# Scan: the step size as a logarithm in the exponents, one diagonal product per head

**Trace summary.** One profiled execution on the slowest core, in us unless ns is written; L12 is line 12 of the kernel. 1 busy time (PEld: TensorE's weight loads), 2 busy tenths in 40 slices (PEclk: granted clock), 3 DMA queues, 4 the chain that ended last, 5 costly groups with the idle time before them and its releaser, 6 DMA issues. The chain is left out here.

```text
span 3287.8 us, 43629 instructions
## 1 busy us (share of the span) xinstructions
PE 3098.7 (94%) x16570; PEld 2628.7 (80%) x16570; DVE 2165.9 (66%) x3294; ACT 1181.9 (36%) x2273; POOL 1482.7 (45%) x1151
## 2 busy tenths in 40 slices
PE   4999989899999999999998999989899999999997
PEld 3798878788778888888886789878787778887886
DVE  8758977685676566635667467946776575555556
ACT  5267742361433222221113347732443322322113
POOL 0544222354434445446555464213454454555665
PEclk9999999999999999999999999999999999999999
DMA  8200042003122433425331200031022122224331
GB/s 329 97 1 1 1 144 73 15 27 128 58 77 75 148 124 124 138 86 205 125 114 45 90 1 1 1 129 33 17 87 83 66 102 77 77 94 156 97 96 64
DMA packets 96175, 280.13 MB, mean 85 GB/s; under 512 B 8416, under 2 KB 21856, under 8 KB 94560
## 3 DMA queue, kind: packets, MB, share of 16 engines
q1 hardware_dynamic: 91264, 257.42, 22.8%
q10 hardware_dynamic: 4704, 19.92, 1.5%
HBM read 224.89 MB, written 52.43 MB: 84 GB/s over the span
## 5 line engine op out<-in xcount | busy, mean ns | idle before, releaser
L3976 DVE SCALAR_TENSOR_TENSOR x_res<-ps,mod,x_res 128x512 f32<-128x512 f32 (+1 forms) x448 | 308.2, 689 | 234.8 <-PE ps L214 234.0
L3381 POOL TENSOR_TENSOR h_a_lo<-f_wraw,h_a_hi 128x512 fp32r<-128x512 f32 x126 | 183.1, 1469 | 390.7 <-ACT h_a_hi L3376 390.7
L212 PE MATMUL ps<-f_ahi,f_whi 128*128 128x512 f32 (+1 forms) x896 | 341.4, 381 | 11.2 <-DVE x_res L3976 8.4
L214 PE MATMUL ps<-f_ahi,f_wlo 128*128 128x512 f32 (+1 forms) x896 | 328.1, 366 | 0.0
L213 PE MATMUL ps<-f_alo,f_whi 128*128 128x512 f32 (+1 forms) x896 | 327.9, 366 | 0.0
L213 PE MATMUL ps<-h_lo,h_a_hi 128*128 128x512 f32 (+1 forms) x720 | 249.8, 347 | 0.0
L212 PE MATMUL ps<-h_hi,whic 128*128 128x512 f32 (+1 forms) x544 | 199.0, 366 | 15.0 <-DVE wloc L464 15.0
L212 PEld LDWEIGHTS ps<-f_ahi,f_whi 128*128 128x128 f32 x896 | 169.8, 189 | 51.7 <-DVE x_res L3976 12.3
L3732 POOL TENSOR_TENSOR f_alo<-f_gated,f_ahi 128x512 fp32r<-128x512 f32 (+1 forms) x95 | 120.1, 1281 | 180.6 <-ACT f_ahi L3922 180.5
L213 PE MATMUL ps<-h_lo,whic 128*128 128x512 f32 (+1 forms) x544 | 197.0, 362 | 0.0
L214 PE MATMUL ps<-h_hi,wloc 128*128 128x512 f32 (+1 forms) x544 | 196.7, 362 | 0.0
(11 more groups left out here) (395 smaller groups left out, 8988.1 us busy)
## 6 DMA issues: line engine op xcount, KB each, us to landing
f_wraw<-in_w_ffn SPq DMA_DIRECT2D x130, 512.0 KB, 4.5
ada_w<-in_w_ada SPq DMA_DIRECT2D x56, 512.0 KB, 6.0
h_hi_f<-in_w_ada SPq DMA_DIRECT2D x56, 512.0 KB, 4.0
o_wraw<-in_w_out SPq DMA_DIRECT2D x28, 512.0 KB, 3.6
act_spill<-f_gated SPq DMA_DIRECT2D x20, 640.0 KB, 3.3
wrawc<-in_w_in SPq DMA_DIRECT2D x24, 512.0 KB, 4.2
f_gated<-act_spill SPq DMA_DIRECT2D x19, 640.0 KB, 5.2
x_spill<-x_res ACTq DMA_DIRECT2D x16, 640.0 KB, 5.6
```

Source lines behind the costliest of these rows:

```text
L212: pe.matmul(out, w_hi, h_hi, start=first, stop=False)
L214: return pe.matmul(out, w_lo, h_hi, start=False, stop=last)
L3381: pool.tensor_tensor(self.flat(self.lo[f]), src, raw(self.flat(self.hi[f])), ALU.subtract) \
L3976: dve.scalar_tensor_tensor(out=x, in0=pl.bank(down_bank(i) + d % 2, tn), scalar=pl.mod[:, G2 + n, who:who + 1], in1=x, op0=ALU.mult, op1=A ...
```

**Timings so far.**

- median of 3 runs: 3288.69 us (3285.17 to 3290.09)
- the profiled execution's own time: 3289.66 us
- span of its profile: 3287.8 us
- TensorE (PE) busy: 3098.7 us (94%)
- VectorE (DVE) busy: 2165.9 us (66%)
- ScalarE (ACT) busy: 1181.9 us (36%)
- GpSimd (POOL) busy: 1482.7 us (45%)
- granted TensorE clock, mean: 0.977

**Computes.**

```python
def ssd_scan(xs, dt, a, bm, cm, h0, with_y):
    xd = (xs * dt[..., None]).reshape(bsz, nc, C_CHUNK, nh, hp)
    acum = jnp.cumsum((dt * a).reshape(bsz, nc, C_CHUNK, nh), axis=2)
    ...
    seg = acum[:, :, :, None, :] - acum[:, :, None, :, :]
    lmat = jnp.exp(jnp.where(causal[None, None, :, :, None], seg, -jnp.inf))
    scores = jnp.einsum('bclhn,bcshn->bclsh', ch, bh) * lmat
    y_diag = jnp.einsum('bclsh,bcshp->bclhp', scores, xd)
    y_off = jnp.einsum('bclhn,bchpn->bclhp', ch, h_start) * jnp.exp(acum)[..., None]
    return (y_diag + y_off).reshape(bsz, n, nh, hp), h_final
```

**Modification.** The logarithm of the step size is made once per layer and enters as a third pair of rows per head in the products that give the exponents. The exponentials of both directions are added on GpSimd (`sum_exponents`), VectorE multiplies the sum alone by the B-C products, and TensorE makes one diagonal product per head with plain x. From the third output on, half of the `steps` tile is written by GpSimd (`late_steps`) where ScalarE wrote all of it.

```diff
@@ -149,6 +149,7 @@
         self.dt, self.dta, self.eac, self.cdec, self.wde = (
             at(f"step_{x}", [P, TT, 2 * CH], F32, kb=191 + 0.625 * j)
             for j, x in enumerate(("dt", "dta", "eac", "cdec", "wde")))
+        self.log_dt = at("log_dt", [P, TT, 2 * CH], F32, kb=166)
         self.mixab = at("mix_ab", [P, 4, TT, P], F32, kb=90)
         self.mixc = at("mix_c", [P, TT, 512], F32, kb=150)
         self.ps = ctx.enter_context(nc.psum_tensor("ps", [P, 8 * 512], F32))
@@ -1419,7 +1420,7 @@
     dend, biased, size, decay, log1 = (pl.at(f"{tag}_step{d}", [P, TT, 2 * CH], F32, kb=80 + 0.625 * d)
                                        for d in range(5))
     av = pl.at(f"{tag}_av", [P, 2 * CH], F32, kb=84)
-    step, acted = pl.sem(f"{tag}_step"), pl.sem(f"{tag}_acted")
+    step, acted, log_in = pl.sem(f"{tag}_step"), pl.sem(f"{tag}_acted"), pl.sem(f"{tag}_log_in")
     sums = (((AFTER, dend, FW), (BEFORE, dend, BW), (UPTO, eac, FW)),
             ((FROM, eac, BW), (ONES, cdec, slice(0, 2 * CH))))
     STEP_AT = 2
@@ -1567,6 +1568,8 @@
                 take(at, 2)
                 take(at, 0)
                 if at.n == 0:
+                    act.wait_ge(log_in, 1)
+                    act.activation(pl.log_dt[:, :, :], pl.log_dt[:, :, :], ACT.Ln)
 
                     ada.silu(act)
                 if at.n >= 4:
@@ -1605,6 +1608,7 @@
             chain(dve.tensor_tensor(dend[:, :, :], dend[:, :, :], log1[:, :, :], ALU.add))
             chain(dve.scalar_tensor_tensor(out=dt[:, :, :], in0=biased[:, :, :], scalar=0.0,
                                            in1=dend[:, :, :], op0=ALU.max, op1=ALU.add))
+            dve.tensor_scalar(pl.log_dt[:, :, :], dt[:, :, :], 1.0e-37, None, ALU.max).then_inc(log_in, 1)
             chain(dve.scalar_tensor_tensor(out=dta[:, :, :], in0=dt[:, :, :], scalar=-1.0,
                                            in1=av[:, :].unsqueeze(1).broadcast_to([P, TT, 2 * CH]),
                                            op0=ALU.mult, op1=ALU.mult))
@@ -1654,10 +1658,10 @@
     at = pl.at
     hb = at(f"{tag}_hb", [P, TT + 1, 512], F32, kb=0)
     zt = [at(f"{tag}_z{s}", [P, 512], F32, kb=22 + 2 * s) for s in range(2)]
-    ROWS = 8 * CH
+    ROWS = 12 * CH
     steps = [at(f"{tag}_steps{i}", [P, CH, P], F32R, kb=26 + 4 * i) for i in range(2)]
     picks = [at(f"{tag}_picks{i}", [P, 2, P], F32R, kb=68 + i) for i in range(2)]
-    sides = at(f"{tag}_sides", [P, TT, 2, 4, CH], F32R, kb=52)
+    sides = at(f"{tag}_sides", [P, TT, 3, 4, CH], F32R, kb=52)
     turned_sides = at(f"{tag}_turned_sides", [ROWS, TT * P], F32, kb=63)
     shut = [at(f"{tag}_shut{d}", [P, 4, P], F32R, kb=kb) for d, kb in enumerate((74, 184))]
     ident = at(f"{tag}_ident", [P, P], F32R, kb=189)
@@ -1668,7 +1672,7 @@
     both = lambda name, shape, kb0, kb1: [at(f"{tag}_{name}{s}", [P, *shape], F32, kb=kb)
                                           for s, kb in enumerate((kb0, kb1))]
     e_f, e_b = both("ef", [CH, P], 34, 170), both("eb", [CH, P], 38, 174)
-    xd_f, xd_b, xfe = both("xdf", [512], 42, 178), both("xdb", [512], 44, 180), both("xfe", [512], 46, 182)
+    xfe = both("xfe", [512], 46, 182)
     hf = [at(f"{tag}_hf{s}", [P, 512], F32, kb=48 + 2 * s) for s in range(2)]
     t1, t2 = (at(f"{tag}_t{d}", [P, 512], F32, kb=57 + 2 * d) for d in range(2))
     xskip = both("skip", [512], 61, 187)
@@ -1692,7 +1696,7 @@
     xb = pl.xb
     staged1, s_full, scaled1, h_done = sem("staged1"), sem("s_full"), sem("scaled1"), sem("h_done")
     z_in = [sem(f"z_in{s}") for s in range(2)]
-    names = ("xfe_in", "xd_in", "skip_in", "steps_in", "seg_full", "exp_f", "exp_b", "g_full", "e_done",
+    names = ("xfe_in", "e_sum", "skip_in", "steps_in", "late_steps_in", "seg_full", "exp_f", "exp_b", "g_full", "e_done",
              "st_full", "h_scaled", "hf_done", "off_full", "diag_full", "y1", "y2", "y3", "y4", "y5", "y_done",
              "sq_done", "sides_hi", "sides_in", "turned", "kept", "folded", "shut_in", "padded")
     q = {n: sem(n) for n in names}
@@ -1745,13 +1749,31 @@
                 if y is None:
                     return
                 if y >= 2:
-                    pool.wait_ge(q["diag_full"], y - 1)
-                pool.tensor_tensor(heads(xd_f[s][:, :]), x, per_head(dt, c, FW), ALU.mult) \
-                    .then_inc(q["xd_in"], 1)
-                pool.tensor_tensor(heads(xd_b[s][:, :]), x, per_head(dt, c, BW), ALU.mult) \
-                    .then_inc(q["xd_in"], 1)
+                    pool.wait_ge(q["y4"], y - 1)
                 skip_w = pl.prm[:, DSKIP:DSKIP + CH].unsqueeze(2).broadcast_to([P, CH, HD])
                 pool.tensor_tensor(heads(xskip[s][:, :]), x, skip_w, ALU.mult).then_inc(q["skip_in"], 1)
+
+            def late_steps(o):
+
+                y = output(o)
+                if y is None or y < 2:
+                    return
+                pool.wait_ge(q["seg_full"], 2 * y - 2)
+                pool.wait_ge(q["steps_in"], 2)
+                values = turned_sides[0:4 * CH, P * y:P * (y + 1)].unsqueeze(1).broadcast_to([4 * CH, 4, P])
+                of_head = low[0:4 * CH, 4:CH].unsqueeze(2).broadcast_to([4 * CH, 4, P])
+                pool.tensor_tensor(steps[y % 2][0:4 * CH, 4:CH, :], values, of_head, ALU.mult) \
+                    .then_inc(q["late_steps_in"], 1)
+
+            def sum_exponents(o):
+
+                y, s = output(o), o % 2
+                if y is None:
+                    return
+                pool.wait_ge(q["exp_f"], y + 1)
+                pool.wait_ge(q["exp_b"], y + 1)
+                both_ways, backwards = (e[s][:, :, :].rearrange("p h l -> p (h l)") for e in (e_f, e_b))
+                pool.tensor_tensor(both_ways, both_ways, backwards, ALU.add).then_inc(q["e_sum"], 1)
 
             def add_skip(o):
 
@@ -1763,9 +1785,13 @@
                 pool.tensor_tensor(t2[:, :], t2[:, :], xskip[s][:, :], ALU.add).then_inc(q["y4"], 1)
             end_factor(0)
             factors(0)
+            sum_exponents(0)
             for o in range(TT):
                 if o + 1 < TT:
                     end_factor(o + 1)
+                late_steps(o + 2)
+                if o + 1 < TT:
+                    sum_exponents(o + 1)
                 add_skip(o)
                 if o + 1 < TT:
                     factors(o + 1)
@@ -1785,7 +1811,7 @@
             def turn(r):
 
                 if r == 0:
-                    pe.wait_ge(q["sides_in"], 4)
+                    pe.wait_ge(q["sides_in"], 6)
                 else:
                     pe.wait_ge(q["kept"], r)
                 for i, c in enumerate(rounds[r]):
@@ -1799,6 +1825,8 @@
                 if y is None:
                     return
                 pe.wait_ge(q["steps_in"], y + 1)
+                if y >= 2:
+                    pe.wait_ge(q["late_steps_in"], y - 1)
                 if y == 0:
                     pe.wait_ge(q["shut_in"], 3)
                     pe.wait_ge(q["padded"], 4)
@@ -1858,20 +1886,17 @@
                 mm.then_inc(q["off_full"], 1)
 
             def diagonal(o):
-                y, s = output(o), o % 2
+                c, y, s = chunk(o), output(o), o % 2
                 if y is None:
                     return
                 pe.wait_ge(q["e_done"], y + 1)
-                pe.wait_ge(q["xd_in"], y * 2 + 2)
                 if y >= 1:
                     pe.wait_ge(q["y5"], y)
                 else:
                     pe.wait_ge(q["kept"], len(rounds))
                 for h in range(CH):
                     out = pl.bank(5)[:, HD * h:HD * (h + 1)]
-                    pe.matmul(out, e_f[s][:, h, :], xd_f[s][:, HD * h:HD * (h + 1)], start=True, stop=False)
-                    mm = pe.matmul(out, e_b[s][:, h, :], xd_b[s][:, HD * h:HD * (h + 1)], start=False,
-                                   stop=True)
+                    mm = pe.matmul(out, e_f[s][:, h, :], xb[:, c, HD * h:HD * (h + 1)], start=True, stop=True)
                 mm.then_inc(q["diag_full"], 1)
 
             for o in range(TT - 1):
@@ -1903,7 +1928,7 @@
                 if y is None:
                     return
                 if y == 0:
-                    act.wait_ge(q["folded"], 10)
+                    act.wait_ge(q["folded"], 13)
                 else:
                     act.wait_ge(q["seg_full"], 2 * y - 2)
                 act.wait_ge(q["kept"], y // 4 + 1)
@@ -1911,7 +1936,7 @@
                 for d in range(2):
                     act.activation(picks[y % 2][0:ROWS, d, :], src, ACT.Identity, bias=one[0:ROWS, d:d + 1],
                                    scale=sign[0:ROWS, d:d + 1])
-                for h in range(CH):
+                for h in range(CH if y < 2 else CH // 2):
                     ins = act.activation(steps[y % 2][0:ROWS, h, :], src, ACT.Identity, bias=high[0:ROWS, h:h + 1],
                                          scale=low[0:ROWS, h:h + 1])
                 ins.then_inc(q["steps_in"], 1)
@@ -1943,6 +1968,8 @@
             for d in range(2):
```

(24 more changed lines are left out.)

**Outcome.** The kernel now needs 0.64% more time.

The changed kernel takes 3309.09 us (median of 4 runs, 3306.70 to 3311.41) against 3289.39 us for the kernel before it on the same chip: ratio 1.0064, 95% interval 1.0051 to 1.0077, or 19.7 us slower. The profiled execution took 3309.45 us, with a span of 3307.7 us.

What follows compares the result with a forecast made beforehand. A once-per-chunk wait cycle between GpSimd and VectorE was to replace TensorE as the limit, likeliest 9.7 us against 8.56. 14 chunks add 15 us, loop starts and ends near zero: 3303 us, 8 times in 10 between 3289 and 3316.

Steps and rivals of the forecast that it cites:

- The ring: Scan loop: GpSimd's end factor, late steps and sum, then VectorE's multiplications, close and state; 9.3 to 10.3 us per chunk, likeliest 9.7.
- TensorE's saving would be real but not seen: Scan loop: eight diagonal products instead of 16 bring TensorE from 8.56 to about 6.8 us per chunk, but it then waits.
- 14 times 1.1 is 15 us more: Scan's full chunks, 8 iterations in the first layer and 6 in the second: each 1.1 us longer, 15 us in all.
- Near zero together: Loop ends: first sum delays each 1 to 2 us, last chunk returns 2 to 3, small additions ahead; no net change.
- few small copies and additions: Ahead of the scan's loops: small added work, counted with the late first sum and shorter last chunk as near zero.
- The strongest way to the other side: Scan loop: GpSimd shorter or ready early, TensorE the limit at 6.8 us; 17 periods 1.75 us less, 3259 us; held unlikely.

**Why the prediction was right in its direction and number, and wrong in where half of the time lay.**

**The main cause.** The change put the sum of the two exponentials on GpSimd behind an operation that waits for VectorE's state, and VectorE's next state behind that sum. The ring takes 9.30 us per chunk against the 8.56 us that TensorE had set before, 8.7 us in the 12 full chunks. Beside it each of the two loops starts later, by 2.7 and 6.5 us. The time went from 3289.39 to 3309.09 us, 19.7 us slower; in the traces the scan is 19.2 us longer. With the sum moved ahead of that operation, and all work kept, the kernel took 3287.61 us beside 3286.75 for the kernel before on the same chip. With the steps tile written whole by ScalarE again, which takes one GpSimd operation out of the ring, the chunk fell from 9.30 to 8.30 us and the kernel took 3288.96 us beside 3286.14.

**TensorE's saving would be real but not seen: right.** The prediction held that eight diagonal products instead of sixteen save 1.75 us of TensorE's time per chunk, hidden behind the ring. TensorE was busy for 15.36 of 20 us inside the changed loop. With the sum ahead and the steps tile back on ScalarE 12 of 16 chunks fell to between 5.7 and 7.4 us, and the kernel to 3276.54 us, 9.6 below the one before.

**The ring and its terms: right, at its short end.** Foretold were 9.3 to 10.3 us, likeliest 9.7. The end factor and the late steps came 1.00 us apart (1.05 each was taken), the sum took 2.39 (2.1 to 2.55), and the addition of the partial sums took 0.77 where 1.25 had been the mean before. In the kernel before, that addition ran beside GpSimd's reads; in the ring GpSimd is nearly through by then. The estimate that the sum would cost nearly twice a two-operand addition of half the width was good: 2.39 against 2 times 1.26. A page of the Trainium skill, "GPSIMD Engine Reference", section 3.1 on elementwise work, states 4497 ns for a two-input addition of 2048 float32 elements; half of that, 2.25 us, is an estimate for this sum, and the trace's 2.33 to 2.39 us is near it.

**"14 times 1.1 is 15 us more": mis-sized.** This term put the ring's excess over the chunk before (1.1 us, from the likeliest 9.7) on 14 chunks. It measured 8.7 us: 12 full chunks at 0.72 us. The second output of each layer, counted among the 14, adds 1.5 us.

**"Near zero together" for the start and end of each loop: this step failed.** It measured 9.2 us at the start and -0.1 at the end, where 2 to 4 us more and 4 to 6 us less had been set against each other.

- At the start, the sum's place is 3.7 us: with the first sum alone put ahead, the first multiplication came 1.3 us earlier in the first layer and 2.4 in the second, though the median of that run shows no gain (19.9 us above the kernel before, where the changed kernel is 19.7 above it). The other 5.4 us stayed. In the second layer, VectorE's stretch from the first constant to the first backward state grew from 5.4 to 6.9 us: 0.8 us are three added operations, the rest lies in small ones that took longer, as the 0.76 us of a one-column operation that took 0.16 before. The loop of the backward states after it grew from 12.5 to 14.4 us. VectorE's timeline of that loop (start us, us, engine, line, operation) in the kernel before and then in the changed one:

```profile
2353.53 0.69 DVE L2066 TENSOR_TENSOR s_hb<-s_hb,step_cdec 128x512 f32<-128x512 f32 x1
...
2354.98 0.69 DVE L2066 TENSOR_TENSOR s_hb<-s_hb,step_cdec 128x512 f32<-128x512 f32 x1
```

```profile
2363.45 1.44 DVE L2097 TENSOR_TENSOR s_hb<-s_hb,step_cdec 128x512 f32<-128x512 f32 x1
...
2365.65 0.69 DVE L2097 TENSOR_TENSOR s_hb<-s_hb,step_cdec 128x512 f32<-128x512 f32 x1
...
2367.10 1.44 DVE L2097 TENSOR_TENSOR s_hb<-s_hb,step_cdec 128x512 f32<-128x512 f32 x1
```

- The three long ones (1.44 us) each start 0.15 us behind a GpSimd operation from SBUF (the first of these at 2363.30), and three of the loop's eight backward states paid 0.75 us. All six traces with the change show three long ones there (1.43 to 1.56 us). That the "few small copies and additions" moved VectorE against GpSimd is the likely reason; it is read from the traces, and no run isolates it.
- At the end, the shorter work was given back, in two places. The first is VectorE's addition of the partial sums in the turn behind the full ones. It stands here for the first loop of the changed kernel, below the two GpSimd operations that ran beside it:

```profile
738.06 1.03 POOL L1754 TENSOR_TENSOR s_skip<-xb_tok,prm 128x512 f32<-128x512 f32 x1
739.06 2.33 POOL L1776 TENSOR_TENSOR s_ef<-s_ef,s_eb 128x1024 f32<-128x1024 f32 x1
```

```profile
738.88 3.07 DVE L2041 TENSOR_TENSOR s_t<-s_t,s_t 128x512 f32<-128x512 f32 x1
```

- In this turn the sum follows at once on the skip factor, and the addition took 3.07 us instead of 0.77. The second loop shows 3.07 us as well, so 4.6 us in both, as much as the 4 to 6 us that the prediction gave back at the end. TensorE stood idle for 2.83 us until the state behind it was done.
- The second place is TensorE's clock. Windows (stretch, its length, busy us and instructions of PE, PEld, DVE, ACT and POOL, granted clock, DMA share, GB/s) and timeline of the kernel before at the end of the first loop, then the timeline of the changed one:

```profile
725.00:735.00 10.00, 10.00 (x65) 9.00 (x65) 8.87 (x13) 2.85 (x6) 5.30 (x6) 1.00 0.09 27
```

```profile
733.57 1.08 PE L1856 MATMUL ps<-s_hf,c_feat 128*128 128x256 f32 x4
```

```profile
747.59 2.02 PE L1884 MATMUL ps<-s_hf,c_feat 128*128 128x256 f32 x4
749.41 1.91 PE L1884 MATMUL ps<-s_hb,c_feat 128*128 128x256 f32 x4
751.11 2.22 PE L1899 MATMUL ps<-xb_tok,s_ef 128*128 128x64 f32 x16
```

- The same products with the forward state take 2.02 us instead of 1.08. The granted clock of the changed kernel is 0.66 from 745 to 755 us, a mean over its two levels (1.2 and 2.4 GHz), after TensorE had been busy for only 5.58 of the 10 us ahead. In the kernel before it was busy for all of the 10 us ahead, at full clock. No run isolates either of the two.

**The strongest way to the other side did not come about.** By it TensorE would stay the limit at 6.8 us per chunk and the kernel take 3259 us. It asked that GpSimd's operations be shorter than the rows or ready early. They were neither: VectorE waited 3.24 us per chunk for the sum. The price was also too high: it counted 17 periods, where 16 lie between the first and last outputs of the two layers, and with both rings open the kernel still took 3276.54 us.

So the predicted 3303 us, with 3289 to 3316 as its range, held the measured 3309.09 by a true mechanism, while two sizes erred in opposite directions: 15 us for the chunks where it was 8.7 and 1.5, and nothing for the ends where it was 9. That the two errors partly cancelled is luck.

**What to carry to other kernels.**

When work moves to a less busy engine, walk once around the loop in each engine's program order and add up the operations between two handovers. Here two added operations behind one wait turned a 1.75 us saving on the busiest engine into a loss of 0.7 us per chunk, and once that ring was opened the next one stood at 8.35 us. Look also at the turns that differ from the rest: in the one behind the full ones the sum came to lie beside VectorE's addition and cost 2.3 us. Price the start of a short loop as carefully as its steady part: over 8 to 10 chunks it was worth as much.

**What the runs showed of the hardware.**

- A VectorE operation with both inputs in SBUF is held back by a GpSimd operation that is already running: the last multiplication took 1.41 instead of 0.69 us when it started 0.62 us behind GpSimd's 1.49 us write of the steps, and the scaling of the state took 2.84 instead of 0.69 when it started 0.13 us behind the 2.42 us sum. That is about the rest of the GpSimd operation and then its own time, not a shared rate. Where a second GpSimd operation followed at once, VectorE was held through that one too: the addition that began at 738.88, in the last tenths of a GpSimd operation, took 3.07 us, the whole 2.33 us sum included. VectorE's operations that read PSUM kept 0.68 to 0.69 us beside GpSimd. The Trainium skill, "SBUF — State Buffer", section "Who interferes with whom", states the same: a VectorE instruction with two SBUF inputs contends with a GpSimd instruction that reads SBUF, and the later one waits for the whole of the first. These traces agree, but for the 3.07 us addition, which waited for more than the operation that it had met.
- GpSimd paid as well where VectorE came first or at the same moment: the same write took 1.03 us alone and 1.49 when it started while VectorE's addition of the partial sums ran, and the same sum 2.39 us in the changed kernel and 2.92 where it started within 0.01 us of VectorE's scaling of the state.
- A write of 32 partitions cost GpSimd as much as one of 128: 1.03 us for 32x512 elements and 1.04 for 128x512, both products with a repeated (broadcast) input.
